# 512-token fp32 projections of the second block, as seven half-size products per panel instead of eight

**Profile.** The page is one execution under the profiler, slowest core; times in us unless marked ns, Lnnn a source line. Parts: engine busy times, 40 slices in busy tenths (PEclk is TensorE's granted clock), DMA queues, the critical chain, the costliest instruction groups (busy, mean ns, idle before and its releaser), DMA issues.

```text
span 2839.6 us, 31122 instructions
## 1 busy us (share of the span) xinstructions
PE 2597.9 (91%) x13399; PEld 1560.4 (55%) x13399; DVE 812.8 (29%) x1772; ACT 449.4 (16%) x1009; POOL 60.6 (2%) x91
## 2 busy tenths in 40 slices
PE   8999999999999999999999998987999998666665
PEld 5678888568886444444444442333556786332322
DVE  2535511335602553333112121112344412110101
ACT  1320010131001022121111101113111311100001
POOL 1010000000000100000000000000100000000000
PEclk9999999999999999999999999999999999777777
DMA  8676453474444310221438999999521358999997
GB/s 298 221 192 173 163 163 133 154 235 149 159 162 152 110 60 31 74 74 59 171 118 361 413 421 421 421 421 390 187 88 61 134 228 340 421 421 421 420 421 312
DMA packets 202972, 664.29 MB, mean 234 GB/s; under 512 B 14226, under 2 KB 60596, under 8 KB 153940
## 3 DMA queue, kind: packets, MB, share of 16 engines
q1 hardware_dynamic: 193952, 641.97, 59.1%
q0 software_dynamic: 8688, 20.28, 2.9%
q10 hardware_dynamic: 196, 0.06, 0.0%
HBM read 661.12 MB, written 9.57 MB: 236 GB/s over the span
## 4 chain that ended last, share of the span: by engine, by line
PE 74%; DMA 20%; DVE 3%; ACT 2%; issue 1%; ACTq 0%; DVEq 0%
PE ps L519 40%; DMA ring<-in_w_e 20%; PE ps L1195 8%; PE ps L540 8%; PE ps L743 5%; PE ps L1145 1%; PE ps L1172 1%; PE ps L715 1%; PE ps L635 1%; PE ps L999 1%; PE ps L1021 1%; PE ps L954 1%; PE ps L967 1%; PE ps L942 1%; PE ps L651 1%
## 5 line engine op out<-in xcount | busy, mean ns | idle before, releaser
L519 PE MATMUL ps<-normed,ring 128*128 128x256 f32 (+1 forms) x3392 | 915.8, 430 | 4.7 <-ACT normed L2105 2.5
L519 PEld LDWEIGHTS ps<-normed,ring 128*128 128x128 f32 x3392 | 642.4, 191 | 254.9 <-issue 178.8
L1195 PE MATMUL ps<-ring,arena 128*32 128x256 f32 (+1 forms) x4344 | 589.4, 528 | 179.2 <-DMA ring<-in_w_e 173.6
L1195 PEld LDWEIGHTS ps<-ring,arena 128*32 128x32 f32 (+1 forms) x4344 | 194.3, 133 | 554.2 <-DMA ring<-in_w_e 263.3
L519 PE MATMUL ps<-arena,ring 128*128 128x256 f32 (+1 forms) x832 | 254.0, 462 | 1.3 <-DVE small L1321 1.3
L540 PE MATMUL ps<-ring,normed 128*128 128x512 f32 x512 | 222.8, 593 | 0.0
L519 PEld LDWEIGHTS ps<-arena,ring 128*128 128x128 f32 x832 | 156.1, 190 | 88.1 <-issue 73.1
L1402 DVE COPY arena<-ps 128x256 f32<-128x256 f32 (+1 forms) x102 | 55.7, 554 | 401.3 <-PE ps L519 145.8
L540 PEld LDWEIGHTS ps<-ring,normed 128*128 128x128 f32 x512 | 96.2, 190 | 116.6 <-issue 116.4
L743 PE MATMUL ps<-arena,ring 128*128 128x256 f32 x704 | 152.3, 379 | 0.0
L743 PEld LDWEIGHTS ps<-arena,ring 128*128 128x128 f32 x704 | 133.8, 190 | 18.2
(11 more groups left out here) (266 smaller groups left out, 1847.5 us busy)
## 6 DMA issues: line engine op xcount, KB each, us to landing
ring<-in_w_e SPq DMA_DIRECT2D x363, 1024.0 KB, 20.3
ring<-in_w_in SPq DMA_DIRECT2D x56, 1024.0 KB, 7.4
ring<-in_w_ada SPq DMA_DIRECT2D x48, 1024.0 KB, 7.6
ring<-in_ffn_w_up SPq DMA_DIRECT2D x88, 512.0 KB, 6.4
ring<-in_ffn_w_down SPq DMA_DIRECT2D x22, 1024.0 KB, 5.6
ring<-in_dil_w_qkv SPq DMA_DIRECT2D x18, 1024.0 KB, 5.2
arena<-in_w_e SPq DMA_DIRECT2D x16, 1024.0 KB, 9.1
ring<-in_sb_w_qkv SPq DMA_DIRECT2D x12, 1024.0 KB, 15.0
```

What stands on the lines that cost most here:

```text
L519: ins = mm(o[:, 0:n], slots[k // 4][:, k % 4, f * P:(f + 1) * P], src[:, k, 0:n], start=k == 0, stop=k == kts - 1)
L1195: ins = mm(o[w * g:w * g + w, 0:cols], lhs(2 * c + j), part, start=c == 0 and j == 0, stop=c == KT // 2 - 1 and j == 1)
```

**Starting point.**

| what | before |
|---|---|
| median of 3 runs | 2841.44 us (2841.38 to 2844.13) |
| span of the profiled execution | 2839.6 us |
| PE busy | 2597.9 us, 91% |
| DVE busy | 812.8 us, 29% |
| ACT busy | 449.4 us, 16% |
| ring loads, q1 | 641.97 MB, 59.1% of 16 DMA engines |

**Computes.**

```python
for i in range(DEPTH):                                  # DEPTH = 2
    last = i == DEPTH - 1
    h = modulate(rmsnorm(x, g_norm1[i]), sh1, sc1)      # 256 tokens of x
    hc = modulate(rmsnorm(xc, g_norm1[i]), sh1c, sc1c)  # 256 tokens of the context
    ka, va, kb, vb, qa, qb, u, v, gates = _split(h @ w_in[i], KV_SIZES + Q_SIZES)
    if last:
        kac, vac, kbc, vbc = _split(hc @ w_in[i][:, :KV_COLS], KV_SIZES)
    else:
        kac, vac, kbc, vbc, qac, qbc, uc, vcc, gatesc = _split(hc @ w_in[i], KV_SIZES + Q_SIZES)
    ya = neighbourhood_attn(...)
    yb = diff_head_norm(diff_attn_blocks(...), da_subln_g[i], lam_init)
    yc = gmlp_gate(jax.nn.gelu(u), jax.nn.gelu(v), gm_ln_g[i], gm_ln_b[i], gm_w_s[i], gm_b_s[i])
    x = x + gt1 * branch_merge(ya, yb, yc, gates, w_branch[i], w_out[i])
    ...
    x = x + gt2 * ec_moe(h2, w_router[i], w_e1[i], w_e3[i], w_e2[i])   # 16 experts, 32 tokens each
```

**Modification.** Seventeen panels that multiply all 512 tokens (13 in layer 0: v, three of the first and three of the second attention, six of the gates; 4 in layer 1: keys and values) are computed by Strassen's scheme in Winograd's form. The panel is seen as 2x2 blocks: rows 0-511 / 512-1023 of the weights by columns 0-255 / 256-511, and tokens of x / of the context. Seven products of 8 (K 4 x 2) tiles of 256 columns replace eight such. DVE forms four sums of weight blocks per panel (one overwrites a ring block; three are kept) and four of token blocks per layer (one overwrites `H`). The kept sums take the place of ring slots 6, 7 and 8 while such panels run, so the ring has six slots there; the next chunks go back to the three slots when the last product that reads a sum is done. ACT copies products p6 and p2 out, DVE adds the others. Tanh of a gate panel now follows once on the assembled 4x512 tile. The order of the panels is unchanged; some of DVE's steps of gelu and layer norm are interleaved with the additions.

```diff
+SUM_SLOT = 6
+PRODUCTS = ("p6", "p2", "p1", "p7", "p5", "p3", "p4")
...
+def slot_plan(in_ring, narrow):
+
+    last = [-1] * NSLOT
+    slot_of, before, back = [], [], {}
+    for r, n in enumerate(in_ring):
+        inside = any(lo <= n < hi for lo, hi in narrow)
+        s = min(range(SUM_SLOT if inside else NSLOT), key=lambda s: last[s])
+        if s >= SUM_SLOT:
+            passed = [w for w, (lo, hi) in enumerate(narrow) if hi <= n and (last[s] < 0 or in_ring[last[s]] < lo)]
+            if passed:
+                back[r] = passed[-1]
+        slot_of.append(s)
+        before.append(last[s])
+        last[s] = r
+    return slot_of, before, back
...
+            def products(rows=False):
...
+                def product(name):
+                    if name == PRODUCTS[0]:
+                        taken = next_chunks(2)
+                        for slot, loaded, count in taken:
+                            pe.wait_ge(loaded, count)
...
+                        panel.update(p1=(low[:, :, 0:S], H[:, 0:4, 0:S]), p2=(high[:, :, 0:S], H[:, 4:8, 0:S]),
+                                     p3=(S4_W, H[:, 4:8, S:2 * S]), p4=(high[:, :, S:2 * S], T4_H),
+                                     p5=(low[:, :, S:2 * S], T1_H), p6=(S2_W, T2_H), p7=(S3_W, H[:, 0:4, S:2 * S]))
+                    if name in ("p6", "p3"):
+                        pe.wait_ge(sums_ready.sem, sums_ready.nth("pe"))
+                    w, t = panel[name]
+                    o = banks.open("a" if name in ("p6", "p2") else "v")
+                    if banks.due:
+                        pe.wait_ge(*banks.due)
+                    for j in range(2):
+                        for k in range(4):
+                            still, moving = (t, w) if rows else (w, t)
+                            ins = mm(o[:, j * S:(j + 1) * S], still[:, k, j * P:(j + 1) * P], moving[:, k, :], start=k == 0, stop=k == 3)
...
-                gemm_T(1, H, 2 * S)
-                gemm_N(1, H, 4)
-                gemm_T(1, H, qtok)
+                gemm_products()
+                gemm_products(rows=True)
+                if last:
+                    gemm_T(1, H, qtok)
+                else:
+                    gemm_products()
...
-                       fill=tiles_T(H, 2 * S) + tiles_N(H, 4) + tiles_T(H, qtok))
+                       fill=products() + products(rows=True) + (tiles_T(H, qtok) if last else products()))
...
-                gemm_T(1, H, qtok, readers=("a",))
+                if last:
+                    gemm_T(1, H, qtok, readers=("a",))
+                else:
+                    gemm_products()
+                    sums_done.append(state["summed"])
...
-                if r >= NSLOT:
-
-                    at = freed_at[r - NSLOT]
+                if r in slot_back:
+                    sp.wait_ge(banks.filled, sums_done[slot_back[r]])
+                elif slot_before[r] >= 0:
+
+                    at = freed_at[slot_before[r]]
...
+            def prepare(part, ahead):
+
+                low, high, loaded, _ = turned_panels[panels_read[0] + ahead]
+                if part == 0:
+                    for sem_, count in loaded:
+                        v.wait_ge(sem_, count)
+                    ve.tensor_tensor(S3_W, low[:, :, 0:S], low[:, :, S:2 * S], ALU.subtract).then_inc(v_step.sem, v_step.up())
+                    v.wait_ge(v_step.sem, v_step.made)
+                    ve.tensor_tensor(low[:, :, S:2 * S], low[:, :, S:2 * S], high[:, :, S:2 * S], ALU.add).then_inc(v_step.sem, v_step.up())
+                    v.wait_ge(v_step.sem, v_step.made)
+                    ve.tensor_tensor(S2_W, low[:, :, S:2 * S], low[:, :, 0:S], ALU.subtract).then_inc(sums_ready.sem, sums_ready.up())
+                else:
+                    v.wait_ge(sums_ready.sem, sums_ready.made)
+                    ve.tensor_tensor(S4_W, high[:, :, 0:S], S2_W, ALU.subtract).then_inc(sums_ready.sem, sums_ready.up())
...
+            def assemble(name, dst, rows=False, more=True):
+
+                if name in ("p6", "p2"):
+                    return
+                c11, c12, c21, c22 = (part_of(dst, rows, f, t) for f in (0, 1) for t in (0, 1))
...
+                if name == "p1":
+                    v.wait_ge(banks.freed["a"], turned_panels[panels_read[0]][3]["p2"])
+                    ve.tensor_tensor(c11, c11, o, ALU.add).then_inc(v_step.sem, v_step.up())
+                    ins = ve.tensor_tensor(c12, c12, o, ALU.add)
+                if name == "p7":
+                    ins = ve.tensor_tensor(c21, c12, o, ALU.add)
+                if name == "p5":
+                    ve.tensor_tensor(c22, c21, o, ALU.add).then_inc(v_step.sem, v_step.up())
+                    ins = ve.tensor_tensor(c12, c12, o, ALU.add)
+                if name == "p3":
+                    ins = ve.tensor_tensor(c12, c12, o, ALU.add)
+                if name == "p4":
+                    ins = ve.tensor_tensor(c21, c21, o, ALU.subtract)
+                ins.then_inc(banks.freed["v"], banks.free("v"))
+                if name == "p7" and more:
+                    prepare(0, 1)
+                if name == "p3" and more:
+                    prepare(1, 1)
...
+                if not last:
+                    half_tokens(i)
+                    prepare(0, 0)
+                    prepare(1, 0)
                 for g in range(4):
                     evac(UT[:, g, 0:qtok], qtok)
-                for t in range(qtiles):
-                    evac(VG[:, t, :], 512)
+                if last:
+                    for t in range(qtiles):
+                        evac(VG[:, t, :], 512)
+                    half_tokens(i)
+                    context_half()
+                    prepare(0, 0)
+                    prepare(1, 0)
+                else:
+                    context_half()
+                    assemble_all(VG, rows=True)
...
```

More of the change, by code:

```diff
@@ L223, in weight_chunks @@
         for c0 in (6, 7, 0, 1, 4, 2, 3, 5):
+            if c0 == (7 if i else 6):
+                narrow.append(len(out))
             panel(w, c0 * BRANCH)
+            if i and c0 == 5:
+                narrow[i] = (narrow[i], len(out))
             if i and c0 == 6:
@@ L230, in weight_chunks @@
                 panel(w, 8 * BRANCH + b * D + half * BRANCH)
+                if i == 0 and b == MERGE_ORDER[2] and half:
+                    narrow[i] = (narrow[i], len(out))
                 panel(a["w_branch_2"][i][b], half * BRANCH, BRANCH)
@@ L378, in build @@
         state = {"chunk": 0}
+        sums_ready, half_sums = sig("weight_sums_ready"), sig("token_sums_of_halves_ready")
+        normed_at, sums_done, turned_panels = [], [], []
+        SUM = ring[:, SUM_SLOT * SLOT:NSLOT * SLOT].rearrange("p (m k n) -> p m k n", m=6, k=4)
+        S2_W, S3_W, S4_W, T1_H, T2_H, T4_H = (SUM[:, m] for m in range(6))
         X_STAGE, C_STAGE, ROW_STAGE, RELB, BUCKET, DROW = 0, 20480, 4096, 4800, 4832, 8192
@@ L486, in chunk @@
                 r = ring_turn[n]
-                return (ring[:, (r % NSLOT) * SLOT:(r % NSLOT + 1) * SLOT], slot_loaded[r % NSLOT],
-                        16 * sum(len(chunks[m]) for m in in_ring[r % NSLOT:r + 1:NSLOT]))
+                at = slot_of[r]
+                return (ring[:, at * SLOT:(at + 1) * SLOT], slot_loaded[at],
+                        16 * sum(len(chunks[m]) for m, place in zip(in_ring[:r + 1], slot_of) if place == at))
             def next_chunks(k):
@@ L546, in tiles_N, with gemm_products @@
                 return [lambda t=t: tile(t) for t in range(tiles)]
+            def products(rows=False):
+                panel = {}
+                def product(name):
[3 more added lines that the diff above has]
+                            pe.wait_ge(loaded, count)
+                        low, high = (slot.rearrange("p (k n) -> p k n", k=4) for slot, _, _ in taken)
+                        turned_panels.append((low, high, [(loaded, count) for _, loaded, count in taken], {}))
+                        panel.update(p1=(low[:, :, 0:S], H[:, 0:4, 0:S]), p2=(high[:, :, 0:S], H[:, 4:8, 0:S]),
[11 more added lines that the diff above has]
+                            ins = mm(o[:, j * S:(j + 1) * S], still[:, k, j * P:(j + 1) * P], moving[:, k, :], start=k == 0, stop=k == 3)
+                    ins.then_inc(banks.filled, 1)
+                    turned_panels[-1][3][name] = sum(r[-1] == "a" for r in banks.uses)
+                    if name in ("p5", "p4"):
+                        chunks_done(1)
+                    if name == "p4":
+                        state["summed"] = len(banks.uses)
+                return [lambda name=name: product(name) for name in PRODUCTS]
+            def gemm_products(rows=False):
+                for step in products(rows):
+                    step()
             def gemm_T(panels, src, n, kts=KT, readers=("v",), fresh=False):
@@ L903, in _ @@
                     ada_part()
-                gemm_N(1, H, qtiles)
-                if last:
+                    gemm_N(1, H, qtiles)
```

(134 more changed lines are left out.)

46 lines of the change are left out of this document (38 added, 8 removed).

**Outcome.**

| | before | after |
|---|---|---|
| median | 2842.78 us (4 runs) | 2802.07 us (2801.3 to 2803.53, 4 runs) |
| span of the profiled execution | 2839.6 us | 2800.7 us |
| PE busy | 2597.9 us, x13399 | 2551.8 us, x14215 |
| DVE busy | 812.8 us | 948.9 us |
| ACT busy | 449.4 us | 464.7 us |

What follows compares the result with a forecast made beforehand. PE was taken to bound the kernel where the change acts. The saving of 57 us less losses of 6.5, 5 and 5 us gave about 40 us, so 2801 us, range 2786 to 2822.

Steps and rivals of the forecast that it cites:

- The saving per panel: In the 17 panels, 112 matmuls of 256 columns take about 24.3 us instead of 27.63: 3.4 us less each, 57 us.
- DVE off the path: Per panel, DVE's work grows from 2.8 to 9.4 us but fits beside 24 us of PE, mostly off the path.
- The start of layer 1's products: At layer 1's key panel, sums behind the last v copy take about 9 us, PE covers some 2.5: 6.5 us lost.
- The load at the end of layer 0's gates: After layer 0's last gate panel, the next chunk's load, into a slot that held sums, is issued late: 5 us lost.
- Waits in the attention steps: In the attention steps, DVE's softmax queues behind the sums, causing small waits: 5 us lost.
- The gain passes through the load-bound experts: Behind layer 0, experts bound by loads at 404 GB/s start from full buffers; the whole stage moves forward, keeping the gain.
- The strongest way to the other side: PE and DVE hand-overs fail to overlap; each panel waits for its four sums, 4.6 us by 17 or 78 us: 2874 us.

**Why the prediction came out right, and which of its steps missed.**

The forecast was 2801 us from 2841 us; 2802.07 us was measured. The main cause stands: in these stages TensorE (PE in the profile) is what everything waits for, and it has one product in eight less to do. Before, it was busy for all of the 190 us from 1210 to 1400 us, and in the changed kernel it is for all of the 190 us from 1170 to 1360 us, both at a granted clock of 1.00. Seven half-size products instead of eight save 3.30 us in each of 17 panels, 56.1 us in all. That this is what made the kernel faster was tested by giving the work back: with one product per panel multiplied twice and all else left, the kernel took 2863.08 us, 61.0 us more, and was slower than the kernel before by 20.7 us. So the other parts of the change (tanh over a whole gate panel, gelu steps between the additions, the smaller ring) do not add up to a gain: taken together with the sums and the slightly slower rate of shorter matmuls they cost time.

**The saving per panel** was put at 3.4 us (57 us in all) from 27.63 us for 64 matmuls of 512 columns and 13.98 us for 64 of 256. It is 3.30 us, 56.1 us in all. The rounding helped: scaled straight, 13.98 us by 112/64 is 24.5 us, which would have given 3.2 us per panel and 54 us; both durations run a little beyond the start of what follows. By the starts of panels a 512-column matmul of the trace takes 429.2 ns (27.47 us by 64) and a 256-column one 215.8 ns (24.17 us by 112), which is 1.2 ns above the half. The Trainium skill, in "TensorE: Matmul & The Clock Gate", section "Wait — 56ns, not 53.3ns?", tells of a fixed cost of about 2.5 ns per matmul at the full clock. The traces agree, if each matmul of the trace counts as one: twice 215.8 less 429.2 is 2.4 ns.

**DVE off the path** was the claim that its 9.4 us per panel fit beside 24 us of PE, because the sums of a panel are formed while the one before it is multiplied. It is 9.7 us, and the claim holds: with all block sums left out the kernel took 2791.83 us, 10.2 us less, and with only the sums at the start of layer 1 moved ahead of two copies it took 2791.99 us, 10.1 us less. All other sums together, 16 panels' worth, cost nothing that these two times can tell. From the first of layer 0's panels to the matmuls behind the last it is 476.09 us with the sums and 475.77 us without. The order of DVE's work shows how, here in the third of the panels (start us, us):

```profile
957.93 0.69 DVE L1795 TENSOR_TENSOR arena<-arena,ps 128x512 f32<-128x512 f32 x1
958.54 1.22 DVE L1748 TENSOR_TENSOR ring<-ring 128x1024 f32<-128x1024 f32 x1
...
961.05 1.23 DVE L1752 TENSOR_TENSOR ring<-ring 128x1024 f32<-128x1024 f32 x1
```

The third sum is done at 962.28 us. PE, at 3.453 us per product, began this panel at 942.49 us and comes to the next one at 966.67 us: 4.4 us to spare.

**The start of layer 1's products** was put at 6.5 us lost, 9 us of sums behind the last v copy less 2.5 us that PE can cover. The place was right and the size too small: PE waits 3.92 and 2.72 us there, 6.64 in all, and then its next 16 matmuls take 5.57 us instead of 3.62. That is 8.6 us. With the four transposes between the two waits, slower too (1.09 us instead of 0.63), and the gaps, the place costs 9.4 us: from the matmuls ahead of it to those behind it is 15.00 us, and 5.63 us in the kernel whose sums come earlier. That kernel's time is 10.1 us shorter.

**The load at the end of layer 0's gates** was put at 5 us lost, since the branch weights are the first to go back to a slot that held sums and are only fetched when the last product is done. The forecast took 7.4 us from the page of the profile, the median of 56 loads, for an upper bound, and put its own estimate at 5 us; this load took 5.11 us. The chain of waits has it as it was told:

```profile
1340.43 24.19 PE ps L603 x112
1364.62 0.02 issue
1364.64 5.11 DMA ring<-in_w_branch
1369.75 0.04 issue
1369.80 15.86 PE ps L550 x32
```

Again the wait itself was right (5.19 us), and the 32 matmuls behind it, 15.86 us instead of 13.90, were not in the sum: 7.1 us. With that chunk sent to another slot the wait is gone and they take 13.90 us; that kernel took 2797.36 us.

**Waits in the attention steps** were put at 5 us lost, with no row behind the figure: softmax on DVE was to queue behind the sums. This step missed, and in sign: the transposes of the first attention waited 4.3 us for softmax before and 1.7 us after, and with all sums left out it is 1.7 us as well, so the sums do not delay it. A likely reason for the gain, not tested: one product of 3.45 us now stands in nearly every step (21 over 20 steps), where a tile of 6.9 us stood in some (12 over 20), so PE more often has something to do while DVE and ACT work on a row.

**The gain passes through the load-bound experts.** This held: the changed kernel is 37.3 us ahead of the kernel before at the first matmul of layer 0's experts and 37.0 us at their last scatter, though PE waits for loads 68 times in between, 36.6 us in all; in layer 1 it is 41.6 us ahead at both ends. The stream moves as a whole with PE: just ahead of these experts, from about 1422 to 1442 us in the changed kernel, no load runs at all: SP waits 28.3 us there for PE to have read a slot.

So the total came out within 1.1 us partly by luck, since two misses cancelled. The two places cost 5.0 us more than forecast (9.4 and 7.1 instead of 6.5 and 5 us), mostly by the slower matmuls behind each wait, which the sum left out. The attention gave 2.6 us back where 5 us were to be lost, 7.6 us the other way, and the saving was 0.9 us smaller. From the trace: 56.1 - 9.4 - 7.1 + 2.6 = 42.2 us, against 41.6 us that the changed kernel is ahead at the last scatter and 40.7 us between the medians. The 0.6 us between the first two is small shifts that were not followed up.

The strongest way to the other side, each panel waiting for its own four sums, did not happen. The order of DVE's work leaves room for them: the next panel's first three sums stand right behind the third addition of the panel at hand, made from the fourth product, when three products of 3.45 us each are left to PE. In all 17 panels PE waited for weight sums once, 2.7 us at the start of layer 1.

**What to carry to other kernels.**

A scheme that trades matrix work for vector additions can pay where TensorE is busy all the time and VectorE is idle most of it; here 136 us more of VectorE bought 56 us of TensorE, and the cost lay at the seams, where the first sums and the first load after the scheme had nothing to hide behind. Look at those seams first: one chunk in another slot and eight sums ahead of two copies are worth about 5 and 10 us on top of the 40.7; the two were not run together. Price a wait of TensorE of some microseconds with the slower matmuls behind it, not by its length alone.

**What the runs showed of the hardware.**

Behind waits of 5.2 us, and of 3.9 and 2.7 us close together, TensorE ran at half its clock for a while. The stretches of the changed kernel around the wait at 1364.6 us (length, busy us of PE, PEld, DVE, ACT, POOL, the granted clock, DMA share, GB/s):

```profile
1355.00:1364.00 9.00, 9.00 (x43) 7.93 (x42) 1.97 (x3) 0.00 (x0) 0.00 (x0) 1.00 0.00 0
1364.00:1369.80 5.80, 0.61 (x4) 0.20 (x2) 0.84 (x2) 3.19 (x2) 0.00 (x0) 0.74 0.68 226
1369.80:1371.80 2.00, 2.00 (x3) 0.97 (x4) 0.00 (x0) 0.00 (x0) 0.00 (x0) 0.50 1.05 398
1371.80:1373.80 2.00, 2.00 (x4) 0.83 (x3) 0.00 (x0) 0.00 (x0) 0.00 (x0) 0.56 1.05 388
1373.80:1376.00 2.20, 2.20 (x6) 0.95 (x5) 0.54 (x1) 0.00 (x0) 0.00 (x0) 1.00 1.05 388
```

The clock is at its upper level (2.4 GHz) until PE stops, falls to 0.50 (1.2 GHz) within the wait (it is at 0.50 from 1367 us on), and is back at 1.00 some 4 us after PE resumed; the 32 matmuls, 15.86 us, cost 1.96 us more than at the upper level. The same wait of 5.2 or 5.3 us made them 16.12, 16.27 and 16.56 us in the executions with the early sums, with the eighth product and without sums. The wait of layer 1 shows the same, 1.95 us over 16 matmuls.

Short waits may or may not do this. The same wait of 1.73 us in the first attention left the clock at 1.00 in the changed kernel's execution and in the one without sums. It was followed by a lower clock where the first chunk behind the gates goes to another slot, and where the layer 1 sums come early (16 matmuls behind it take 4.81 and 5.19 us instead of 3.62). The same stretch of the changed kernel and of the one with the chunk in another slot:

```profile
1008.00:1012.00 4.00, 4.00 (x23) 3.05 (x22) 1.73 (x4) 1.99 (x7) 0.00 (x0) 1.00 0.00 0
```

```profile
1008.00:1012.00 4.00, 4.00 (x15) 3.34 (x15) 0.83 (x2) 2.14 (x7) 0.00 (x0) 0.71 0.00 0
```

The second execution is 1.7 us later behind this place, though all instructions up to it are the same. So single executions of the same instructions differ by some microseconds, here 1.7 us at this place and 2.7 us in the last scatter matmuls. That may be why an edit worth 7.1 us in the trace showed 4.7 us between medians of four; it is not shown, as only one execution of each kernel was traced.
